# Lower parts of the weight tiles made in place over the raw tiles, in a ring of eight slots, with three tiles of the second MLP product fetched out of turn

**Profile.** One profiled execution on the slowest core, in us unless ns is written; L12 is line 12 of the kernel. 1 busy time (PEld: TensorE's weight loads), 2 busy tenths in 40 slices (PEclk: granted clock), 3 DMA queues, 4 the chain that ended last, 5 costly groups with the idle time before them and its releaser, 6 DMA issues.

```text
span 1177.5 us, 15635 instructions; the slowest of 8 cores (1169.2 to 1177.5 us)
## 1 busy us (share of the span) xinstructions
PE 1025.7 (87%) x6234; PEld 792.4 (67%) x6234; DVE 904.4 (77%) x928; ACT 766.8 (65%) x730; POOL 111.4 (9%) x152
## 2 busy tenths in 40 slices
PE   5989999999999999999999988687787877686776
PEld 5977878888888988898888865354454543354343
DVE  5679577767698688689779798787777787777776
ACT  6686475666566566666576576676766676666664
POOL 1012101010021211211212100000000000000000
PEclk9999899999999999999999999999999899988988
DMA  9877689888989799879978999999999999999995
GB/s 286 266 234 267 212 276 291 267 278 262 302 258 326 264 281 307 298 258 293 300 264 274 301 299 337 318 333 334 341 341 342 338 342 321 340 323 338 339 325 190
DMA packets 52025, 349.26 MB, mean 297 GB/s; under 512 B 6114, under 2 KB 6515, under 8 KB 11504
## 3 DMA queue, kind: packets, MB, share of 16 engines
q1 hardware_dynamic: 48960, 338.24, 87.6%
q0 software_dynamic: 2992, 10.01, 2.6%
HBM read 341.61 MB, written 6.62 MB: 296 GB/s over the span
## 4 chain that ended last, share of the span: by engine, by line
PE 41%; DMA 25%; DVE 17%; ACT 9%; issue 6%; POOL 2%; SPq 0%; DVEq 0%; ACTq 0%
DMA raw<-weights 25%; DVE w_lo L1180 12%; ACT w_hi L932 8%; PE acc L695 6%; PE acc L718 6%; PE acc L696 6%; PE acc L697 6%; PE acc L719 6%; PE outs L672 3%; PE scored L672 3%; PE sums L672 1%; POOL tots L607 1%; POOL k L598 1%; DVE suffix L1210 1%; DVE hid_t L1288 0%
## 5 line engine op out<-in xcount | busy, mean ns | idle before, releaser
L1180 DVE TENSOR_TENSOR w_lo<-raw,w_hi 128x2048 fp32r<-128x2048 f32 x316 | 725.7, 2303 | 218.7 <-ACT w_hi L932 215.6
L932 ACT ACTIVATE w_hi<-raw 128x2048 fp32r<-128x2048 f32 x316 | 602.9, 1911 | 199.3 <-DMA raw<-weights 173.5
L695 PE MATMUL acc<-a_parts,w_hi 128*128 128x264 f32 x880 | 256.4, 291 | 7.6 <-DVE w_lo L1180 7.5
L696 PE MATMUL acc<-a_parts,w_hi 128*128 128x264 f32 x880 | 251.3, 286 | 0.0
L697 PE MATMUL acc<-a_parts,w_lo 128*128 128x264 f32 x880 | 251.0, 285 | 0.0
L718 PE MATMUL acc<-w_hi,own_h 128*80 128x512 f32 x416 | 170.4, 410 | 15.7 <-DVE w_lo L1180 13.4
L695 PEld LDWEIGHTS acc<-a_parts,w_hi 128*128 128x128 f32 x880 | 167.7, 191 | 13.1 <-DVE w_lo L1180 10.8
L718 PE MATMUL acc<-w_hi,own_a 128*80 128x512 f32 x320 | 132.0, 413 | 46.1 <-DVE w_lo L1180 43.2
L696 PEld LDWEIGHTS acc<-a_parts,w_hi 128*128 128x128 f32 x880 | 167.7, 191 | 1.3 <-issue 0.7
L697 PEld LDWEIGHTS acc<-a_parts,w_lo 128*128 128x128 f32 x880 | 166.9, 190 | 0.0
L719 PE MATMUL acc<-w_lo,own_h 128*80 128x512 f32 x416 | 164.2, 395 | 0.0
(11 more groups left out here) (229 smaller groups left out, 977.1 us busy)
## 6 DMA issues: line engine op xcount, KB each, us to landing
raw<-weights SPq DMA_DIRECT2D x316, 1024.0 KB, 8.0
raw<-weights SPq DMA_DIRECT2D x12, 256.0 KB, 6.4
work<-x_t SPq DMA_DIRECT2D x4, 528.0 KB, 9.6
st<-state_gla POOLq DMA_DIRECT2D x4, 512.0 KB, 12.0
gla_prompt<-ps POOLq DMA_DIRECT2D x8, 256.0 KB, 7.6
gla_sample<-st POOLq DMA_DIRECT2D x4, 512.0 KB, 9.4
st<-state_hgrn POOLq DMA_DIRECT2D x4, 256.0 KB, 8.9
hgrn_prompt<-ps POOLq DMA_DIRECT2D x4, 256.0 KB, 8.0
```

Of the source, the lines that this page charges most:

```text
L695: pe.matmul(sums, hi[:, cols], a_hi[:, kt, :], start=kt == 0, stop=False)
L696: pe.matmul(sums, hi[:, cols], a_lo[:, kt, :], start=False, stop=False)
L932: act.activation(w_hi[:, i % PART_N, :], raw_of(i), ACT.Copy).then_inc(hi_made, 1)
L1180: dve.tensor_tensor(w_lo[:, i % PART_N, :], raw_of(i), w_hi[:, i % PART_N, :].bitcast(F32), ALU.subtract).then_inc(lo_made, 1)
```

**Starting point.**

| | us |
|---|---|
| median of 3 runs | 1217.2 (1177.24 to 1257.59) |
| profiled execution | 1179.3 |
| span of its slowest core | 1177.5 |
| TensorE busy (matmul) | 1025.7 (87%) |
| VectorE busy | 904.4 (77%) |
| ScalarE busy | 766.8 (65%) |
| HBM over the span | 341.61 MB read, 296 GB/s |

**Computes.**

```python
def _layer(x, s_gla, s_hg, lb, norm_mix, w_in, w_gate2, b_gate2, gla_norm, hg_norm,
           w_branch_a, w_branch_b, w_out, norm_mlp, w_up, w_down):
    h = _rmsnorm(x, norm_mix)
    proj = h @ w_in                       # 2048 -> D_IN
...
    o_a, s_a = _chunked_gated_linear_attention(qa, ka, va, log_ga, s_gla)
...
    o_b, s_b = _chunked_gated_linear_attention(qb, kb, ib, log_f, s_hg)
...
    merged = jax.nn.sigmoid(m_a) * (o_a @ w_branch_a) + jax.nn.sigmoid(m_b) * (o_b @ w_branch_b)
    x = x + merged @ w_out
    hid = jnp.square(jax.nn.relu(_rmsnorm(x, norm_mlp) @ w_up))
    x = x + hid @ w_down                  # 8192 -> 2048
    return x, s_a.astype(x.dtype), s_b.astype(x.dtype)
```

**Change tried.**

`raw` and `w_lo` become two names of the same memory, eight slots of it in place of four and four; VectorE writes the lower part over the raw tile. A slot is loaded again when the product of its tile is done (`mm_done`), no longer when its lower part is made. Three tiles of DN, number 8 of each of its first three blocks of columns, are fetched out of turn in place of the very first: one where it was before, two behind the last value tile. The ring keeps an unused turn for each of them.

```diff
@@ -59,7 +59,7 @@
 UNITS = HA + HG_B
 
 
-RAW_N, PART_N, ACC_N = 4, 4, 3
+RAW_N, PART_N, ACC_N = 8, 4, 3
 
 AHEAD = 3
 
@@ -334,14 +334,17 @@
             return ctx.enter_context(nc.semaphore(name))
 
 
+        raw_at = nc.sbuf_base + -nc.sbuf_base % 32
         raw = sb("raw", [P, RAW_N, QW])
+        w_lo = nc.alloc_sbuf_tensor_at("w_lo", [P, RAW_N, QW], F32R, offset=raw_at)
         w_hi = sb("w_hi", [P, PART_N, QW], F32R)
-        w_lo = sb("w_lo", [P, PART_N, QW], F32R)
-
+
+        a_at = nc.sbuf_base + -nc.sbuf_base % 32
         a_parts = sb("a_parts", [P, 2, KT * T], F32R)
         a_hi = a_parts[:, 0, :].rearrange("p (k t) -> p k t", t=T)
         a_lo = a_parts[:, 1, :].rearrange("p (k t) -> p k t", t=T)
         hid = a_parts[:, :, :].rearrange("p a n -> p (a n)")[:, 0:FT * 2 * OWN].rearrange("p (k t) -> p k t", t=2 * OWN)
+        after_a = nc.alloc_sbuf_tensor_at("after_a", [P, 2 * KT * T - FT * 2 * OWN], F32, offset=a_at + 4 * FT * 2 * OWN)
         own_a = sb("own_a", [P, KT, 2 * OWN], F32R)
         own_b = sb("own_b", [P, KT, 2 * OWN], F32R)
         own_h = sb("own_h", [P, KT, 2 * OWN], F32R)
@@ -429,7 +432,8 @@
         raw_in = [sem(f"raw_in{n}") for n in range(RAW_N)]
         hi_made, lo_made, mm_done = sem("hi_made"), sem("lo_made"), sem("mm_done")
         last_in = [sem(f"last_in{n}") for n in range(4 * IN_PIECES)]
-        last_hi, last_lo, early_in = sem("last_hi"), sem("last_lo"), sem("early_in")
+        last_hi, last_lo = sem("last_hi"), sem("last_lo")
+        early_in = [sem(f"early_in{n}") for n in range(3)]
         acc_free = [sem(f"acc_free{n}") for n in range(ACC_N)]
         full = {n: sem(f"full_{n}") for n in "FSTUW"}
         free = {n: sem(f"free_{n}") for n in "FSTUW"}
@@ -509,19 +513,25 @@
         WHOLE = ST.n - IN_PIECES
         PIECES = [slice(m * CW, (m + 1) * CW) for m in range(4)]
 
-        EARLY = ST.at_quarter["DN", 0, 0]
+        EARLY = [ST.at_quarter["DN", n, 8] for n in range(3)]
         g_left = g_all[:, 4:8, :].rearrange("p a b -> p (a b)")
-        early = [st[:, 0, 1, :], st[:, 1, 1, :], g_left[:, 0:CW], g_left[:, CW:2 * CW]]
-
-        in_ring = [i for i in range(ST.n) if i != EARLY]
-        turn_of = {i: turn for turn, i in enumerate(in_ring)}
+        late = 2 * KT * T - FT * 2 * OWN - QW
+        early_pieces = [
+            [(st[:, 0, 1, :], slice(0, CW)), (st[:, 1, 1, :], slice(CW, 2 * CW)),
+             (g_left[:, 0:CW], slice(2 * CW, 3 * CW)), (g_left[:, CW:2 * CW], slice(3 * CW, QW))],
+            [(after_a[:, 0:QW], slice(0, QW))],
+            [(after_a[:, QW:QW + late], slice(0, late)), (kver_flat[:, 0:QW - late], slice(late, QW))]]
+        AFTER_TOKENS = [ST.at_quarter[(*LAST_TOKENS, 3)] + n for n in (9, 13)]
 
         def raw_of(i):
-            return raw[:, turn_of[i] % RAW_N, :]
+            return raw[:, i % RAW_N, :]
+
+        def lo_of(i):
+            return w_lo[:, i % RAW_N, :]
 
         def raw_there(eng, i):
-            turn = turn_of[i]
-            eng.wait_ge(raw_in[turn % RAW_N], 16 * (turn // RAW_N + 1))
+            fetched = sum(n not in EARLY for n in range(i % RAW_N, i + 1, RAW_N))
+            eng.wait_ge(raw_in[i % RAW_N], 16 * fetched)
 
 
 
@@ -531,8 +541,8 @@
             for c in range(2):
                 sp.dma_start(x_sb[:, 4 * c:4 * c + 4, :], x_t[:, 4 * c:4 * c + 4, :]).then_inc(x_in[c], 16)
             sp.dma_start(rank_w, w_rank).then_inc(rank_in, 16)
-            for turn, i in enumerate(in_ring):
-                if turn == 1:
+            for i in range(ST.n):
+                if i == 1:
                     for c in range(2, 4):
                         sp.dma_start(x_sb[:, 4 * c:4 * c + 4, :], x_t[:, 4 * c:4 * c + 4, :]).then_inc(x_in[c], 16)
                 if i == ST.at_quarter["V", HA + 1, 0]:
@@ -540,13 +550,25 @@
                     for slot in range(2):
                         sp.wait_ge(st_out[slot], 16 * HA // 2)
                     sp.wait_ge(levels_made, GLA_B)
-                    for m, cols in enumerate(PIECES):
-                        sp.dma_start(early[m], weights[EARLY, :, cols]).then_inc(early_in, 16)
-                if turn >= RAW_N:
-
-                    sp.wait_ge(lo_made, in_ring[turn - RAW_N] + 1)
+                    for to, cols in early_pieces[0]:
+                        sp.dma_start(to, weights[EARLY[0], :, cols]).then_inc(early_in[0], 16)
+                if i == AFTER_TOKENS[0]:
+
+                    sp.wait_ge(mm_done, ST.at_quarter[(*LAST_TOKENS, 3)] + 1)
+                    for to, cols in early_pieces[1]:
+                        sp.dma_start(to, weights[EARLY[1], :, cols]).then_inc(early_in[1], 16)
+                if i == AFTER_TOKENS[1]:
+
+                    sp.wait_ge(khat_made, BATCHES)
+                    for to, cols in early_pieces[2]:
+                        sp.dma_start(to, weights[EARLY[2], :, cols]).then_inc(early_in[2], 16)
+                if i in EARLY:
+                    continue
+                if i >= RAW_N:
+
+                    sp.wait_ge(mm_done, i - RAW_N + 1)
                 if i < WHOLE:
-                    sp.dma_start(raw_of(i), weights[i]).then_inc(raw_in[turn % RAW_N], 16)
+                    sp.dma_start(raw_of(i), weights[i]).then_inc(raw_in[i % RAW_N], 16)
                     continue
                 for m, cols in enumerate(PIECES):
                     sp.dma_start(raw_of(i)[:, cols], weights[i, :, cols]).then_inc(last_in[4 * (i - WHOLE) + m], 16)
@@ -685,7 +707,7 @@
                     pe.wait_ge(lo_made, i + 1)
                 if use > 0 and (first or kind in "KV"):
                     pe.wait_ge(acc_free[no], use)
-                hi, lo = w_hi[:, i % PART_N, :], w_lo[:, i % PART_N, :]
+                hi, lo = w_hi[:, i % PART_N, :], lo_of(i)
                 if kind in "KV":
                     for kt in range(KT):
                         if i == 1 and kt == KT // 4:
@@ -870,7 +892,7 @@
 
             pe.wait_ge(lo_made, 1)
             for kt in range(KT):
-                ins = pe.matmul(acc[0][:, 0:T], w_lo[:, 0, kt * P:(kt + 1) * P], a_hi[:, kt, :], start=False,
+                ins = pe.matmul(acc[0][:, 0:T], lo_of(0)[:, kt * P:(kt + 1) * P], a_hi[:, kt, :], start=False,
                                 stop=kt == KT - 1)
             ins.then_inc(mm_done, 1)
 
@@ -922,10 +944,11 @@
                         act.wait_ge(last_in[4 * (i - WHOLE) + m], 16)
                         act.activation(w_hi[:, i % PART_N, cols], raw_of(i)[:, cols], ACT.Copy).then_inc(last_hi, 1)
                     return
-                if i == EARLY:
-                    act.wait_ge(early_in, 16 * 4)
-                    for m, cols in enumerate(PIECES):
-                        ins = act.activation(w_hi[:, i % PART_N, cols], early[m], ACT.Copy)
+                if i in EARLY:
+                    no = EARLY.index(i)
+                    act.wait_ge(early_in[no], 16 * len(early_pieces[no]))
+                    for there, cols in early_pieces[no]:
+                        ins = act.activation(w_hi[:, i % PART_N, cols], there, ACT.Copy)
                     ins.then_inc(hi_made, 1)
                     return
                 raw_there(act, i)
@@ -1167,17 +1190,17 @@
                 if i >= WHOLE:
                     for m, cols in enumerate(PIECES):
                         dve.wait_ge(last_hi, 4 * (i - WHOLE) + m + 1)
-                        dve.tensor_tensor(w_lo[:, i % PART_N, cols], raw_of(i)[:, cols],
+                        dve.tensor_tensor(lo_of(i)[:, cols], raw_of(i)[:, cols],
                                           w_hi[:, i % PART_N, cols].bitcast(F32), ALU.subtract).then_inc(last_lo, 1)
                     return
                 dve.wait_ge(hi_made, i + 1)
-                if i == EARLY:
-                    for m, cols in enumerate(PIECES):
-                        ins = dve.tensor_tensor(w_lo[:, i % PART_N, cols], early[m],
+                if i in EARLY:
+                    for there, cols in early_pieces[EARLY.index(i)]:
+                        ins = dve.tensor_tensor(lo_of(i)[:, cols], there,
                                                 w_hi[:, i % PART_N, cols].bitcast(F32), ALU.subtract)
                     ins.then_inc(lo_made, 1)
                     return
-                dve.tensor_tensor(w_lo[:, i % PART_N, :], raw_of(i), w_hi[:, i % PART_N, :].bitcast(F32),
+                dve.tensor_tensor(lo_of(i), raw_of(i), w_hi[:, i % PART_N, :].bitcast(F32),
                                   ALU.subtract).then_inc(lo_made, 1)
 
             def evac(i, b, j):
```

**After the run.** Run time went down by 1.2%.

The changed kernel takes 1165.53 us (median of 6 runs, 1163.82 to 1239.99), the kernel before 1197.88 us in the same series (1177.24 to 1257.59). In some executions of either kernel the cores of one die have a lower granted clock; without those the ratio is 0.9879, 95% interval 0.9839 to 0.9918, so the change gains 1.2%, some 14 of 1178 us. One per cent is 11.8 us in what follows. The profiled span went from 1177.5 to 1162.0 us.

What follows compares the result with a forecast made beforehand. TensorE was taken as the limit up to about 690 us (first regime), the transfers from 720 us (second). Three gains of 3 us (earlier issue, fewer waits, faster last stage) took 1177 us to about 1168 us, range 1150 to 1205 us.

Steps and rivals of the forecast that it cites:

- About 1168 us, 9 us less: Whole kernel: the forecast time, 9 us less than the 1177 us of the profiled execution, range 1150 to 1205 us.
- Its likeliest class, within 2%: Whole kernel: a time within 2% of before, chance 0.72; faster by over 2% had 0.2, slower by over 2% 0.08.
- The same tile is issued 4.2 us earlier, worth one tile, 3 us: Ring while TensorE limits: waiting for the product issues tiles 4.2 us earlier, so the transfer-limited part starts 3 us richer.
- The further 3 us forecast for TensorE's waits: While TensorE limits: a late split no longer delays transfers, which may save 3 us of products' waits for lower parts.
- More queued transfers lift the last stage alone, 3 us: Last stage: more queued transfers may lift 333 GB/s towards 339, 1.5% of some 200 us, 3 us.
- The two tiles fetched early change places with others, a sum near zero: Behind the last token tile: 2 x 3.1 us of transfers spent early come back in the last stage, sum near zero.
- The subtraction in place keeps its 2.3 us: The split's subtraction: writing the lower part over the raw tile still takes 2.3 us.
- The feared side: Extra transfers starve TensorE and slots held through products delay transfers: 6 us and as much again added, ending at 1190 us.

**Why the prediction was right in kind and too small in its sum.**

The main cause of the 1.2% is the ring, in which a slot is loaded again when its product ends and not when a later tile's lower part is made, with up to six tiles in flight once the transfers limit. The ring alone, with one early tile as before, has a ratio of 0.9896 to the kernel before, the whole change 0.9879; the profiled spans are 1162.8 us, 1162.0 us and, before, 1177.5 us.

- "About 1168 us, 9 us less": the measured 1165.5 us lies in the range of 1150 to 1205 us, and the direction is right, but against the span of 1177 us that it started from, the gain is 14 to 15.5 us. Its likeliest class, within 2%, is what happened.
- "The same tile is issued 4.2 us earlier, worth one tile, 3 us": this term was mis-sized, and it is the step that failed. 4.2 us are the durations of the two halves of a split, 1.9 and 2.3 us; the trace shows 7.1 us between the end of the product eight tiles back and the lower part, since each engine takes up the split behind its other work. By 660 us the changed kernel had moved 185.0 instead of 183.1 MB (mean of the eight cores), nearly two tiles and 5.6 us in place of 3. With the old release put back for tiles 0 to 163 alone, it was 183.1 MB again and the kernel took 1170.5 us: 6.4 us of the gain gone by the profiled spans, 8 us by the ratios. By 700 us the slowest core was 3.17 MB ahead, 197.20 instead of 194.03 MB, three tiles and not one; the part between 660 and 700 us belongs to a free DMA time that the prediction had put at nothing. The further 3 us forecast for TensorE's waits did not show as such: its waits for lower parts went from 7.5 to 6.2 us in the products of keys and values.
- "More queued transfers lift the last stage alone, 3 us": also too small, and sought in the wrong stage. From 333 to 339 GB/s is 1.8% and not 1.5%, 3.6 us by its own sum; the last stage gained 1 us, and the stretch before it 3.8 us. The rate rose over the whole second regime, 336 to 341 GB/s from 700 to 960 us and 332 to 334 from there to 1140. With the old release from tile 164 on, they were 337 and 332 GB/s, and the kernel took 1173.1 us, 8 us of the gain gone by the ratios and 9.0 us by the spans. Part of that is the turn of the regimes, where the engines had been taken as full: they were at 0.94 from 660 to 700 us, and the changed kernel fills them to 0.99.
- "The two tiles fetched early change places with others, a sum near zero": close on top of the new ring, where the two ratios differ by 0.2% and the spans by 0.8 us, which the intervals do not tell from none. It does not hold for the early tiles by themselves. On the old ring they gave 0.27% by the ratio, with an interval that holds zero (0.9936 to 1.0011) and one execution of 1188.2 us in it, but 5.5 us by the profiled spans, for the greater part by filling DMA time that was free up to 700 us (196.1 instead of 195.0 MB by then, mean of the eight cores). The forecast had taken the engines as full there; behind the ring the sum is near zero because the ring has filled the same time. Setting the three side by side in place of sixteen apart left the ratio at 0.9882.
- "The subtraction in place keeps its 2.3 us": 2302 ns against 2303.
- The feared side, an end at 1190 us because slots are held through paused products, has a real mechanism: 4.6 us in which TensorE waited for the squares of the last norm, and an unused turn, made 5 us with the transfers at 85 GB/s. It cost little with eight slots. With only five in the second regime the last stage fell to 303 GB/s, and the kernel took 1184.9 us, slower than before the change (ratio 1.0066, 1.0046 to 1.0086).

Of the room that is left: from 700 to 960 us the changed kernel moves 341 GB/s with the engines' share at 1.00. The Trainium skill, "DMA: Bandwidth & Descriptors", section "Specifications", puts the limit of HBM for one core at about 358 GB/s. Over stretches of 40 us single cores reach up to 350 GB/s in these runs, which agrees with such a limit and does not prove it.

Open: how the 8 to 9 us lost by the second regime's old release divide between the turn of the regimes and the rates behind it was not tried apart. Worked out from the windows of the slowest cores, 1.1 MB less by 700 us are 3.2 us, 4 GB/s less over 260 us 3.1 us, and 2 GB/s less over the last 180 us 1.1 us. Open too is why the losses of the two partial delays, 6.4 and 9.0 us, add up to more than the 10.0 us that separate the old ring with the early tiles from the changed kernel.

**What to carry to other kernels.**

When a ring's release moves from one event to another, measure the distance of the two events in the trace; the durations of the instructions between them leave out the time they wait in line, here 2.9 of 7.1 us. Two changes that fill the same free time must be tried each alone and together: here 14.7 us and 5.5 us made 15.5. In a program that is first limited by compute and then by transfers, bytes moved by the turn are the currency: divide them by the later rate to get the time. Lower parts made in place save memory for more slots, but every pause of the consumer then holds slots, so they need more of them: eight were enough here, five were not.

**What was not expected of the hardware.**

- A share of 1.00 of the DMA engines' time is not the highest rate. From 700 to 960 us it is 1.00 in both kernels, at 336 GB/s with tiles landing 8.1 us behind their issue, and at 341 GB/s with 18.1 us. With the changed kernel's eight slots and its head start kept, but the old release from tile 164 on, it was 8.0 us and 337 GB/s.
- A short pause in the products can empty the queue of a ring whose slots they hold. With eight slots it took a pause of 4.6 us and an unused turn: 5 us at 85 GB/s. With five, each of three pauses of 3 to 6 us did it: 10 us at 170 to 193 GB/s.
